# Last step of a four-layer streaming trunk: output projection planned without the wait for the down projection, and the last two chunks of the result stored in four parts

## The chip, the cores and the metric

The kernel runs on all 8 NeuronCores of one Trainium2 chip. Every core runs the same program on its own share of the batch (one prompt stream of 2,048 positions and four sample streams of 64), with the full set of weights. The metric is the device time in microseconds (us) of the slowest core. Before the change the median of three runs was 3126.24 us.

## The reference

Each of four layers computes, for both kinds of streams:

```
u = rms_norm(x, attn_norm_g) @ w_in                      # q, k, v, conv inputs, mem query
mix = concat[ rms_norm(windowed attention with sinks),   # 512 wide, 8 query heads, 2 kv heads
              rms_norm(short gated convolution),         # 256 wide
              rms_norm(cross attention to 256 memory tokens) ]   # 256 wide
h = x + mix @ w_out                                      # output projection, 1024 x 1024
gate, up = split(rms_norm(h, ffn_norm_g) @ w_gate_up)    # up projection, 1024 x 5632
y = h + (silu(gate) * up) @ w_down                       # down projection, 2816 x 1024
```

It returns y of both streams after the last layer, and per layer the last keys, values, convolution rows and memory keys and values.

## The kernel before

**Tiling.** A core's positions are cut into NG = 4 groups of T = 576 columns (512 of the prompt, 64 of one sample stream). Activations are kept transposed: the 1,024 features lie in 8 chunks of 128 partitions, the 576 columns along the free axis, in float32 for the residual stream (tile `x`, two chunks to a buffer) and bfloat16 for what is multiplied. A matmul covers half of the columns, H = 288, so a pair of accumulators fills two banks of one of four PSUM buffers (`ps`). Residual `x` is updated in place: the output projection and the down projection are each added to it by VectorE.

**Steps.** A step is one layer of one group. The 16 steps run in the order of `seq`: two groups take turns through the four layers, then the other two. The last step (s = 15) is layer 3 of group 3; the step before it is layer 3 of group 2. Groups are independent of each other but for what attention and convolution carry over from group to group within a layer.

**What a step is made of.** Each piece is a generator of operations, called a stream: `s_norm` (input norm into `xa`), `s_heads` and `s_conv` (input projection), `s_attn` (attention, and the norms of the three head groups into `mx`), `s_out` (output projection: 8 chunks of 16 matmuls that read `mx`, then the norm of h, again into `mx`), `s_up` (22 blocks of 32 matmuls that read `mx`, SiLU and product into `act`), `s_down` (8 chunks, each two halves of 22 matmuls that read `act`, each half followed by one add on VectorE, 128x288).

**What sets the order.** A planner, `Weave.run`, merges the streams at build time into one fixed order for each engine. It takes, of the operations that could come next, the one with the earliest start by its own costs, plus `LEAN` (100 ns) times the stream's `prio`; a lower `prio` goes first. The down projection of step s - 1 (`lead`, prio 2) is merged into the attention and output projection (prio 1 and 2.5) of step s. An operation of a later stream in the list is held back while an earlier stream has still to write a key that it names. `s_out` names with `hold` the chunk 7 of the previous group's x, which only the end of the previous down projection writes; it has no use for those data. After the merge the engines run their own lists in order and wait for each other by semaphores for real dependences only.

In all steps but the last there is more in the list: the first part of the next step (`front(s + 1)`). In the last step there is none.

**Weights** come from HBM on GpSimd's DMA queue, one tile a load, into nine buffers `w0` to `w8` (tensors `WA`, 128x2048 a tile, and `WD`, 128x1408). A load waits for the last matmul that reads the buffer's old tile, and is queued behind all loads before it.

**Stores of y** go out on SyncE's queue (SP in the rows): in the last layer, after every second chunk of the down projection, 576 KB with rows of 4,608 bytes.

Of the kernel before, what the change touches and what calls it, by code (L numbers as in the profile page):

```python
# [15 lines left out]
NG = 4  # L16
T = 576
TP = 512
H = 288
# [349 lines left out]
def build_program():  # L369
    nc = bass.Bass("TRN2", target_bir_lowering=False)  # L370
    L = DEPTH
# [4 lines left out]
    def dout(name, shape):  # L376
        return nc.dram_tensor(name, shape, F32, kind="ExternalOutput").ap()
# [12 lines left out]
    yT = dout("yT", [NG, 4, 128, 2 * T])  # L390
# [9 lines left out]
    with ExitStack() as es:  # L400
# [49 lines left out]
        def bk(v, b):  # L450
            return ("ps", v, b)

        def ub(v, b, n, p0=0, p1=128, c0=0):
            return lambda: U[v.idx][p0:p1, 512 * b + c0: 512 * b + c0 + n]
# [15 lines left out]
        def xc(g, c, n=1):  # L470

            v = xv[g][c // 2]
            return lambda: xp[v.idx][:, c % 2, :] if n == 1 else xp[v.idx][:]

        def xk(g, *cs):
            return [("x", xv[g][c // 2], c % 2, si) for c in cs for si in range(2)]
# [6 lines left out]
        def mk(c):  # L483
            return [("x", mv[c // 4], c // 2 % 2, si) for si in range(2)]
# [3 lines left out]
        def mm(out, lhsT, rhs, first, last, reads, wkey, n, inc, tp=None, cost=None):  # L488
            c = n / 2.4 + 2.5 if cost is None else cost
            if tp is None:  # L490
                fn = lambda e: e.matmul(real(out), real(lhsT), real(rhs), start=first, stop=last)  # L491
            else:
                fn = lambda e: e.matmul(real(out), real(lhsT), real(rhs), start=first, stop=last, tile_position=tp[0])  # L493
            return (fn, reads, [wkey], inc, c, None if tp is None else tp[1])
# [10 lines left out]
        def o_tt(out, a, b, op, n, reads, writes):  # L505
            return Op("dve", [(lambda e: e.tensor_tensor(out=real(out), in0=real(a), in1=real(b), op=op), reads, writes, True,  # L506
                               155 + 1.045 * n, None)])
# [15 lines left out]
        def o_dma(q, out, in_, sem, nbytes, row=1024, reads=(), writes=(), after=(), before=(), late=0.0):  # L523
            return Op(q, [(None, list(reads), list(writes), False, 530.0 if q == "pool" else 450.0, None)],
                      dma=(out, in_, sem, nbytes, row, late), after=after, before=before)

        def soon(op, ns=EVAC):

            op.lead = ns
            return op  # L530

        def o_pe(subs, after=(), before=()):
            return Op("pe", subs, after=after, before=before)
# [338 lines left out]
        def s_attn(g, l):  # L872

            yield from out_norm(l, 4, yb[:], [[("yb", c)] for c in range(2)])
            yield from swa_pair(g, l, 0)
            yield from swa_pair(g, l, 1)
            yield from mem_prompt(l, 0)
            yield from swa_pair(g, l, 2)
            yield from mem_prompt(l, 1)
            yield from swa_pair(g, l, 3)  # L880
            yield from mem_sample(l)
            yield from swa_sample(g, l)
            if g < NG - 1:
                yield o_cpy(kcar[l][:], kh[:, 384:512], 128, ["kh"], [("kcar", l)], 0.3)
                yield o_cpy(vcar[l][:], vtok[:, 3, :], 128, ["vtok"], [("vcar", l)], 0.3)
            yield from out_norm(l, 6, pb[:, :, 0:T], [[("pb", c)] for c in range(2)])
            yield from out_norm(l, 0, a_f[:], [["a"]] * 4)

        def s_out(g, l, hold):

            tiles = Tiles([WA[l, 9 + t] for t in range(4)])
            for c in range(8):
                if c % 2 == 0:
                    wv, wkey, loads = tiles.next(8)
                    yield from loads
                u = V("U")
                yield from gemm_unit(u, wv, wkey, 128 * (c % 2), mx, "mx", hold)
                o = lambda c=c: halves(xc(g, c)())
                yield soon(o_tt(o, u2(u, H), o, ALU.add, T, [bk(u, 0), bk(u, 1)] + xk(g, c), xk(g, c)))
            yield from xnorm(g, l, 8, mx, "mx")  # L900

        def s_up(g, l):
            tiles = Tiles([WA[l, 13 + j] for j in range(NJ)])
            for j in range(NJ):
                wv, wkey, loads = tiles.next(8)
                yield from loads
                ug, uu, s = V("U"), V("U"), V("rs")
                yield from gemm_unit(ug, wv, wkey, 0, mx, "mx")
                yield from gemm_unit(uu, wv, wkey, 128, mx, "mx")
                sgv = lambda s=s: halves(rsb[s.idx][:])  # L910
                yield o_act(sgv, u2(ug, H), AF.Silu, T, [bk(ug, 0), bk(ug, 1)], [("rs", s)])
                yield o_tt(halves(act[:, j, :]), u2(uu, H), sgv, ALU.mult, T, [bk(uu, 0), bk(uu, 1), ("rs", s)], [("act", j)])

        def s_down(g, l):
            tiles = Tiles([WD[l, h, c] for c in range(8) for h in range(2)])
            u = V("U")
            for c in range(8):
                w0, k0, l0 = tiles.next(11)
                w1, k1, l1 = tiles.next(11)
                yield from l0  # L920
                yield from l1
                wvs = ((w0, k0), (w1, k1))
                for si in range(2):
                    t0 = H * si
                    subs = [mm(ub(u, si, H), lambda k=k, wvs=wvs: wvs[k // 11][0]()[:, k % 11, :], act[:, k, t0:t0 + H], k == 0, k == NJ - 1,
                               [wvs[k // 11][1], ("act", k)], bk(u, si), H, k in (10, NJ - 1)) for k in range(NJ)]
                    for i in range(0, NJ, 6):
                        yield o_pe(subs[i:i + 6])
                    o = lambda c=c, t0=t0: xc(g, c)()[:, t0:t0 + H]
                    k1 = [xk(g, c)[si]]  # L930
                    yield soon(o_tt(o, ub(u, si, H), o, ALU.add, H, [bk(u, si)] + k1, k1))
                if l == L - 1 and c % 2:
                    yield o_dma("sp", yT[g, c // 2], xc(g, c - 1, 2), "st_y%d" % (c // 2), 589824, 4608, reads=xk(g, c - 1, c))

        def s_x(g, gate=(), late=0.0):
            for i in range(4):
                yield o_dma("sp", xc(g, 2 * i, 2), xT_in[g, i], ("ld_x%d", xv[g][i]), 589824, 4608, reads=gate,
                            writes=xk(g, 2 * i, 2 * i + 1), late=late)
# [77 lines left out]
        seq = [(2 * h + i, l) for h in range(2) for l in range(L) for i in range(2)]  # L1016
        n = len(seq)
# [17 lines left out]
        def front(s, gates=(), mark=None, cmark=None):  # L1035
            g, l = seq[s]
            return [Stream(s_norm(g, l), 12, 1.5), Stream(s_heads(g, l, gates, mark), 16, 3, U=2), Stream(s_conv(g, l, cmark), 12, 4, U=2)]
# [3 lines left out]
        lead = front(0, [xk(0, 4), mk(2)], None, "lc")  # L1041
        lead[2:2] = [Stream(s_memn(), 10, 1.8), Stream(s_mem(0), 16, 3.5, U=1)]
        lead += [Stream(s_x(1, [("lc", 2)], 1500.0), 8, 2), Stream(sinks(), 4, 3)]
        for s, (g, l) in enumerate(seq):
            hold = xk(seq[s - 1][0], 7) if s else ()
            at, ow, up = Stream(s_attn(g, l), 40, 1), Stream(s_out(g, l, hold), 16, 2.5, U=2), Stream(s_up(g, l), 12, 6, U=1)
            nxt = front(s + 1) if s + 1 < n else []
            more = []
            if s > 0 and seq[s - 1][1] == L - 1 and seq[s - 1][0] + 2 < NG:
                more = [Stream(s_x(seq[s - 1][0] + 2, late=3000.0), 8, 2)]  # L1050
            if s % 2 == 1 and l + 1 < L and s < 2 * L:
                more = [Stream(s_mem(l + 1), 16, 2, U=1)]
                if l + 2 == L:
                    for v in mv:
                        v.refs -= 1
            W.run(lead + more + [at, ow] + nxt + [up], lead + more + [at, ow] + nxt[:2], "exp")
            up.quota, up.prio = {}, 1
            dn = Stream(s_down(g, l), 10, 6, U=1)
            if l == L - 1:
                for v in xv[g]:  # L1060
                    v.refs -= 1
            cp = [Stream(copies(), 4, 9)] if s == 0 else []
            for st in nxt[2:]:
                st.prio = 0
            W.run([up] + nxt[2:] + cp + [dn], [up] + nxt[2:] + cp, "silu")
            dn.prio = 2
            lead = [dn]
# [148 lines left out]
```

How the kernel before makes its waits and increments, by code:

```python
    def replay(self, eng, e):  # L120
        for waits, fn, inc in self.prog[eng]:
            for sid, val in waits:
                e.wait_ge(self.semh(sid), val)
            if fn is None:
                continue
            ins = fn(e)
            if inc is not None:
                ins.then_inc(self.semh(inc[0]), inc[1])
```

## Time and profile before

| | |
|---|---|
| Runs | 3126.24, 3124.52, 3628.2 us; median 3126.24 |
| Profiled execution | 3127.66 us |
| Span of it, core 0 (the slowest) | 3126.1 us |
| Spans of the eight cores | 3115.6 to 3126.1 us |
| Mean granted TensorE clock | 0.994 to 0.997 |
| TensorE (PE) busy | 98% of the span |
| VectorE (DVE), ScalarE (ACT), GpSimd (POOL) busy | 42%, 40%, 15% |

The third run is one in which the chip was disturbed; it is compared with nothing. The span counts from the first to the last instruction of a core, the time of the execution also what lies around it. Busy shares are means over stages that differ: what the change is worth depends on one stretch of some 60 us near the end and on the last microseconds.

In the rows, PE is TensorE's matmul side. `mx,w` stands for matmuls of the output projection or of the up projection, `act,w` for those of the down projection, `sqs,ones` for the sums of squares of a norm. L491 and L493 are the helper's lines for matmuls, L500 and L567 those of ScalarE, L506 and L510 those of VectorE, L111 that of all DMAs, so tiles tell more than lines.

### The profile page before, as it was taken

The numbers are of one execution on the slowest core, as the hardware profiler recorded it, in microseconds if no ns is written. First come the engines' busy times: TensorE is split into PE (matmuls) and PEld (weight loads), VectorE is DVE, ScalarE is ACT, GpSimd is POOL, SyncE is SP. The second block draws the span as 40 slices with busy tenths as digits, with TensorE's granted clock in tenths as the row PEclk, the third lists the DMA queues.
The fourth block names the chain that finished last, engine by engine and source line by source line (L and its number), as shares of the span: only waits on it lengthen the run. The fifth ranks groups of instructions, "written<-read, shape, count | busy, mean of one in ns | idle before, by whom it ended". The sixth has DMA issues, their size and how long they took to land.

```text
span 3126.1 us, 64528 instructions; the slowest of 8 cores (3115.6 to 3126.1 us)
## 1 busy us (share of the span) xinstructions
PE 3071.5 (98%) x25368; PEld 2341.3 (75%) x25368; DVE 1315.1 (42%) x2362; ACT 1240.9 (40%) x1826; POOL 459.1 (15%) x860
## 2 busy tenths in 40 slices
PE   6999999999999999999999999999999999999999
PEld 3677778777787787877768777787877878777767
DVE  5626335263352634525244262543525345253321
ACT  6525344253442524435144351534425354352420
POOL 1111111111111111111111111111111111111111
PEclk9999999999999999999999999999999999999999
DMA  9687969789697896979989798796988969789775
GB/s 191 108 133 126 145 99 142 116 135 142 98 145 115 138 140 101 156 112 176 152 140 152 105 141 127 120 141 97 143 121 128 139 99 145 108 134 135 127 134 109
DMA packets 147910, 407.53 MB, mean 130 GB/s; under 512 B 28960, under 2 KB 41376, under 8 KB 147616
## 3 DMA queue, kind: packets, MB, share of 16 engines
q0 software_dynamic: 127360, 378.59, 80.5%
q1 hardware_dynamic: 20256, 24.82, 2.8%
q8 instruction: 209, 3.42, 0.4%
q14 instruction: 85, 0.70, 0.1%
HBM read 768.73 MB, written 14.20 MB: 250 GB/s over the span
## 4 chain that ended last, share of the span: by engine, by line
PE 95%; DMA 3%; DVE 1%; ACT 1%; issue 1%; SPq 0%; DVEq 0%; ACTq 0%
PE ps L491 90%; PE ps L493 5%; DMA o_mv<-rs 1%; DMA x<-xT 1%; DMA o_mk<-rs 0%; DVE xa L510 0%; DMA yT<-x 0%; DVE mx L510 0%; ACT sq L567 0%; DVE x L506 0%; ACT rs L500 0%; SPq L111 0%; ACT pT L500 0%; DVE sqs L506 0%; DVE rs L510 0%
## 5 line engine op out<-in xcount | busy, mean ns | idle before, releaser
L491 PE MATMUL ps<-mx,w 128*128 128x288 bf16 x13312 | 1650.4, 286 | 4.9 <-DVE mx L510 4.9
L491 PEld LDWEIGHTS ps<-mx,w 128*128 128x128 bf16 x13312 | 1303.5, 98 | 336.7 <-issue 7.5
L500 ACT ACTIVATE rs<-ps 128x576 f32<-128x576 f32 (+1 forms) x550 | 353.8, 646 | 1232.6 <-PE ps L491 1212.5
L491 PE MATMUL ps<-act,w 128*128 128x288 bf16 (+1 forms) x5648 | 738.6, 286 | 0.2 <-ACT pT L500 0.2
L506 DVE TENSOR_TENSOR act<-ps,rs 128x576 bf16<-128x576 f32 x352 | 266.8, 758 | 1041.7 <-PE ps L491 1041.7
L491 PEld LDWEIGHTS ps<-act,w 128*128 128x128 bf16 x5648 | 535.7, 98 | 197.1 <-issue 66.7
L111 POOL DMA_DIRECT2D w<-WA x536 | 284.1, 531 | 1717.5 <-PE ps L491 1684.8
L491 PE MATMUL ps<-xa,w 128*128 128x288 bf16 x3328 | 451.8, 289 | 4.0 <-DVE xa L510 3.0
L491 PEld LDWEIGHTS ps<-xa,w 128*128 128x128 bf16 x3328 | 327.8, 99 | 94.4 <-issue 9.2
L506 DVE TENSOR_TENSOR x<-ps,x 128x288 f32<-128x288 f32 (+1 forms) x384 | 212.6, 554 | 236.1 <-PE ps L491 233.8
L111 POOL DMA_DIRECT2D w<-WD x256 | 135.3, 529 | 919.2 <-PE ps L491 798.7
L567 ACT ACTIVATE sq<-x 128x1152 f32<-128x1152 f32 x128 | 146.9, 1159 | 301.7 <-DVE x L506 238.9
L500 ACT ACTIVATE pT<-ps 128x1024 bf16<-128x1024 f32 (+2 forms) x224 | 193.1, 911 | 66.5 <-PE ps L493 66.3
L506 DVE TENSOR_TENSOR sqs<-sq 128x576 bf16<-128x576 f32 x192 | 143.3, 754 | 80.6 <-ACT sq L567 51.2
L500 ACT ACTIVATE rs<-rs 128x576 f32<-128x576 f32 (+1 forms) x198 | 133.0, 674 | 10.5 <-ACT rs L500 0.4
L500 ACT ACTIVATE den<-den 128x512 f32<-128x512 f32 (+2 forms) x208 | 113.3, 567 | 57.0 <-DVE den L506 49.4
L510 DVE SCALAR_TENSOR_TENSOR mx<-x,gtab_sb,rs 128x576 bf16<-128x576 f32 x128 | 94.8, 813 | 48.2 <-ACT rs L500 48.2
L510 DVE SCALAR_TENSOR_TENSOR xa<-x,gtab_sb,rs 128x576 bf16<-128x576 f32 x128 | 99.2, 811 | 11.3 <-ACT rs L500 9.2
L491 PE MATMUL ps<-sqs,ones 128*128 128x288 bf16 (+1 forms) x392 | 79.1, 294 | 24.8 <-DVE sqs L506 22.0
L510 DVE SCALAR_TENSOR_TENSOR uq<-uq,gtab_sb,rs 128x576 bf16<-128x576 bf16 x96 | 77.2, 815 | 48.3 <-ACT rs L500 48.1
L498 ACT ACTIVATE uq<-ps 128x576 bf16<-128x576 f32 x128 | 82.6, 646 | 34.6 <-PE ps L491 33.0
L506 DVE TENSOR_TENSOR den<-ps,esink 128x512 f32<-128x512 f32 (+1 forms) x80 | 50.9, 636 | 84.2 <-PE ps L493 84.1
(102 smaller groups left out, 1242.8 us busy)
## 6 DMA issues: line engine op xcount, KB each, us to landing
w<-WA POOLq DMA_DIRECT2D x536, 512.0 KB, 9.0
w<-WD POOLq DMA_DIRECT2D x256, 352.0 KB, 5.3
x<-xT SPq DMA_DIRECT2D x16, 576.0 KB, 10.9
yT<-x SPq DMA_DIRECT2D x16, 576.0 KB, 8.8
mkcTs<-mkcT POOLq DMA_DIRECT2D x16, 128.0 KB, 7.1
mvcs<-mvc POOLq DMA_DIRECT2D x16, 128.0 KB, 7.7
x<-memT SPq DMA_DIRECT2D x4, 256.0 KB, 11.2
o_mk<-rs SPq DMA_DIRECT2D x6, 128.0 KB, 10.5
```

The source lines that it names most:

```text
L111: self.prog[q].append((waits, lambda e, o=out, i=in_: e.dma_start(out=o, in_=i), (sem, 16)))
L491: fn = lambda e: e.matmul(real(out), real(lhsT), real(rhs), start=first, stop=last)
L493: fn = lambda e: e.matmul(real(out), real(lhsT), real(rhs), start=first, stop=last, tile_position=tp[0])
L498: fn = lambda e: e.activation(out=real(out), in_=real(in_), func=func)
L500: fn = lambda e: e.activation(out=real(out), in_=real(in_), func=func, scale=scale, bias=bias)
L506: return Op("dve", [(lambda e: e.tensor_tensor(out=real(out), in0=real(a), in1=real(b), op=op), reads, writes, True, 155 + 1.045 * n, None)])
L510: return Op("dve", [(lambda e: e.scalar_tensor_tensor(out=real(out), in0=real(a), scalar=s, in1=real(b), op0=ALU.mult, op1=op1), list(read ...
L567: yield Op("act", [(lambda e: e.activation(out=sq[q.idx][:], in_=real(src), func=AF.Square), keys, [("sq", q)], True, 200 + 0.833 * 2 * T, ...
```

## The change

Two edits, both in what the planner is given:

```diff
@@ -929,7 +929,12 @@
                     yield soon(o_tt(o, ub(u, si, H), o, ALU.add, H, [bk(u, si)] + k1, k1))
-                if l == L - 1 and c % 2:
+                if l == L - 1 and c >= 6 and g == NG - 1:
+                    for si in range(2):
+                        t0 = H * si
+                        yield o_dma("sp", yT[g, 3, :, T * (c - 6) + t0:T * (c - 6) + t0 + H], lambda c=c, t0=t0: xc(g, c)()[:, t0:t0 + H],
+                                    "st_z%d" % (2 * (c - 6) + si), 147456, reads=[xk(g, c)[si]])
+                elif l == L - 1 and c % 2:
                     yield o_dma("sp", yT[g, c // 2], xc(g, c - 1, 2), "st_y%d" % (c // 2), 589824, 4608, reads=xk(g, c - 1, c))
@@ -1042,7 +1047,9 @@
         for s, (g, l) in enumerate(seq):
-            hold = xk(seq[s - 1][0], 7) if s else ()
+            hold = xk(seq[s - 1][0], 7) if 0 < s < n - 1 else ()
+            if s == n - 1:
+                lead[0].prio = 3.0
             at, ow, up = Stream(s_attn(g, l), 40, 1), Stream(s_out(g, l, hold), 16, 2.5, U=2), Stream(s_up(g, l), 12, 6, U=1)
```

In the last step `s_out` has no `hold`, and the down projection that is merged with it has prio 3.0 instead of 2, behind the output projection's 2.5. The last two chunks of y of the last group are stored in four parts of 144 KB with rows of 1,152 bytes, each as soon as its own add is done; the other stores stay. The number of matmuls and of all other instructions stays the same, but for three more stores.

**TensorE around the last step's output projection** (`mx,w` x128). Before:

```order
L491 MATMUL ps<-sqs,ones 128x288 x2
L491 MATMUL ps<-act,w 128x288 x114
L491 MATMUL ps<-mx,w 128x288 x128
L491 MATMUL ps<-sqs,ones 128x288 x8
L491 MATMUL ps<-mx,w 128x288 x704
L491 MATMUL ps<-act,w 128x288 x352
```

And with the change, from the same place on (ahead of the first row stand, from the last matmul that reads weight buffer w8 on, 26 more: 2 `sqs,ones`, 22 `act,w` and 2 `sqs,ones`):

```order
L491 MATMUL ps<-act,w 128x288 x12
L491 MATMUL ps<-sqs,ones 128x288 x2
L491 MATMUL ps<-act,w 128x288 x50
L491 MATMUL ps<-mx,w 128x288 x128
L491 MATMUL ps<-act,w 128x288 x4
L491 MATMUL ps<-sqs,ones 128x288 x4
L491 MATMUL ps<-act,w 128x288 x12
L491 MATMUL ps<-sqs,ones 128x288 x2
L491 MATMUL ps<-act,w 128x288 x6
L491 MATMUL ps<-sqs,ones 128x288 x2
L491 MATMUL ps<-act,w 128x288 x70
L491 MATMUL ps<-mx,w 128x288 x704
```

Of the down projection's matmuls 92 (4 + 12 + 6 + 70) have moved from ahead of the output projection to behind it, in between and after the eight `sqs,ones` of the norm. Further up, between the last value matmuls of the first memory attention unit and the last of the attention, 88 `act,w` matmuls are left of 132.

**VectorE at the norm of h** (`x<-ps,x` 128x576 is an add of the output projection, 128x288 one of the down projection, `sqs<-sq` the norm's sums, `mx<-x` the normalized chunks). Before:

```order
L506 TENSOR_TENSOR x<-ps,x 128x576
L506 TENSOR_TENSOR sqs<-sq 128x576
L506 TENSOR_TENSOR x<-ps,x 128x576 x2
L506 TENSOR_TENSOR sqs<-sq 128x576 x2
L510 SCALAR_TENSOR_TENSOR mx<-x,gtab_sb,rs 128x576 x8
L506 TENSOR_TENSOR act<-ps,rs 128x576 x22
```

With the change:

```order
L506 TENSOR_TENSOR x<-ps,x 128x576 x2
L506 TENSOR_TENSOR x<-ps,x 128x288
L506 TENSOR_TENSOR sqs<-sq 128x576 x2
L506 TENSOR_TENSOR x<-ps,x 128x288
L510 SCALAR_TENSOR_TENSOR mx<-x,gtab_sb,rs 128x576 x2
L506 TENSOR_TENSOR x<-ps,x 128x288
L510 SCALAR_TENSOR_TENSOR mx<-x,gtab_sb,rs 128x576 x3
L506 TENSOR_TENSOR x<-ps,x 128x288
L510 SCALAR_TENSOR_TENSOR mx<-x,gtab_sb,rs 128x576 x3
L506 TENSOR_TENSOR x<-ps,x 128x288
L506 TENSOR_TENSOR act<-ps,rs 128x576 x22
```

Five adds of the down projection now stand between the norm's steps, four of them ahead of its last chunks.

**GpSimd's weight loads that follow the four tiles of the output projection** (which are in w8, w4, w1 and w5, as before). Before:

```order
L111 DMA w7<-WA 128x2048
L111 DMA w2<-WA 128x2048
L111 DMA w0<-WA 128x2048
L111 DMA w6<-WA 128x2048
L111 DMA w3<-WA 128x2048
L111 DMA w8<-WA 128x2048
```

With the change:

```order
L111 DMA w8<-WA 128x2048
L111 DMA w4<-WA 128x2048
L111 DMA w1<-WA 128x2048
L111 DMA w5<-WA 128x2048
L111 DMA w7<-WA 128x2048
L111 DMA w2<-WA 128x2048
```

The first four tiles of the up projection now go into the buffers that the output projection frees. The loads ahead of these, those of the output projection among them, have kept their buffers and their places.

## Rows read from the trace of the kernel before

**Rows 1.** the page, part 4: the chain that ended last, by engine

```profile
PE 95%; DMA 3%; DVE 1%; ACT 1%; issue 1%; SPq 0%; DVEq 0%; ACTq 0%
```

**Rows 2.** waits of PE, 2880 to 3100 us: who, us in total, times, longest

```profile
PE ps L491 <- DVE mx L510: 4.9, 8, 2.6
PE ps L491 <- DVE sqs L506: 2.3, 2, 1.2
```

**Rows 3.** timeline of PE: start us, us, instruction [idle before]

```profile
2949.87 14.13 PE L491 MATMUL ps<-act,w 128*128 128x288 bf16 x114
2963.84 15.84 PE L491 MATMUL ps<-mx,w 128*128 128x288 bf16 x128
...
2986.11 0.40 PE L491 MATMUL ps<-mx,w 128*128 128x288 bf16 x1 [2.59 <-DVE mx L510]
...
2991.21 87.97 PE L491 MATMUL ps<-mx,w 128*128 128x288 bf16 x697 [0.33 <-DVE mx L510]
3079.02 43.28 PE L491 MATMUL ps<-act,w 128*128 128x288 bf16 x352
```

**Rows 4.** 2 us windows: PE, PEld, DVE, ACT, POOL busy, PEclk, DMA share, GB/s

```profile
2978.00:2980.00 2.00, 2.00 (x18) 1.49 (x16) 0.80 (x2) 0.00 (x0) 0.00 (x0) 1.00 0.99 150
...
2982.00:2984.00 2.00, 0.64 (x2) 0.14 (x2) 0.73 (x1) 0.39 (x1) 0.00 (x0) 0.63 1.00 154
...
2992.00:2994.00 2.00, 2.00 (x10) 1.21 (x9) 0.00 (x0) 0.39 (x1) 0.00 (x0) 0.50 0.12 23
...
2996.00:2998.00 2.00, 2.00 (x17) 1.56 (x16) 0.76 (x1) 0.00 (x0) 0.53 (x1) 0.95 0.00 0
```

**Rows 5.** chain of waits, 2975 to 3000 us: start us, us, what

```profile
2979.79 0.77 DVE x L506
...
2980.64 1.17 ACT sq L567
...
2985.88 5.20 DVE mx L510 x7
```

**Rows 6.** spans and mean granted clock of two cores

```profile
core 0: 3126.1 us, clock 0.994
core 1: 3124.7 us, clock 0.995
```

**Rows 7.** timeline of PE on core 1, its last group

```profile
3077.64 43.28 PE L491 MATMUL ps<-act,w 128*128 128x288 bf16 x352
```

**Rows 8.** 20 us windows, columns as in Rows 4

```profile
2920.00:2940.00 20.00, 20.00 (x177) 12.51 (x178) 8.32 (x21) 13.31 (x21) 2.34 (x5) 1.00 0.71 118
...
2960.00:2980.00 20.00, 20.00 (x165) 15.87 (x163) 7.76 (x12) 3.38 (x3) 2.64 (x5) 1.00 1.02 187
```

**Rows 9.** the page, part 5: ScalarE's exponentials, busy us, mean ns

```profile
L500 ACT ACTIVATE pT<-ps 128x1024 bf16<-128x1024 f32 (+2 forms) x224 | 193.1, 911 | 66.5 <-PE ps L493 66.3
```

**Rows 10.** timeline of POOL: two weight loads, start us, us

```profile
2941.59 0.53 POOL L111 DMA_DIRECT2D w<-WA  x1 [1.28 <-PE ps L491]
2946.54 0.53 POOL L111 DMA_DIRECT2D w<-WA  x1 [4.42 <-PE ps L491]
```

**Rows 11.** landing of weight loads issued 2941 to 2953, then 2960 to 2980

```profile
DMA to landing us min/median/max: 7.7/8.9/9.9
...
DMA to landing us min/median/max: 14.6/15.9/16.4
```

**Rows 12.** timeline of DVE: the last add

```profile
3122.41 0.46 DVE L506 TENSOR_TENSOR x<-ps,x 128x288 f32<-128x288 f32 x1 [2.17 <-PE ps L491]
```

**Rows 13.** 0.5 us windows at the end, columns as in Rows 4

```profile
3123.40:3123.90 0.50, 0.00 (x0) 0.00 (x0) 0.00 (x0) 0.00 (x0) 0.00 (x0) 1.00 0.35 138
3123.90:3124.40 0.50, 0.00 (x0) 0.00 (x0) 0.00 (x0) 0.00 (x0) 0.00 (x0) 1.00 1.01 415
...
3124.90:3125.40 0.50, 0.00 (x0) 0.00 (x0) 0.00 (x0) 0.00 (x0) 0.00 (x0) 1.00 0.60 231
```

**Rows 14.** landing of the last store of yT

```profile
DMA to landing us min/median/max: 2.9/2.9/2.9
```

## The prediction

> **What bounds the kernel now.** I read the chain of waits first. TensorE carries 95% of it [rows 1], so only two things can shorten the program: time in which TensorE stands still or runs slowly, and the stretch after its last matmul. Next I asked who TensorE waits for in the stretch that the change touches. The list has two lines only, 7.2 us in ten waits, all on VectorE and all around one place [rows 2]. The timeline of TensorE says where: after the 128 matmuls of the last step's output projection come the 8 of the norm's sum, and then the up projection starts with seven single matmuls 0.73 us apart, each behind one more normalized chunk, before it runs freely at 2991.21 [rows 3] (of the seven one row stands). Nothing else of that core's work was left to put there, since the down projection of the step before was already finished ahead of the output projection (114 matmuls in one piece, then the 128).
>
> How much does the gap cost? Full speed is 0.1225 us a matmul: 114 matmuls between 2949.87 and 2963.84. From the start of the output projection (2963.84) to the start of the last down projection (3079.02) lie 115.18 us, and they hold 128 + 8 + 704 = 840 matmuls, worth 102.9 us. So **12.3 us** are lost, more than the 7.2 us of waits. The granted clock explains part of the rest: it falls from 1.00 to 0.50 (2.4 to 1.2 GHz) in the window from 2982, after TensorE had done next to nothing for some 3 us, and it is back at 1.00 only within the window from 2996 [rows 4]. From 2991.2 to 2996.2 TensorE is busy all the time at half speed: 2.5 us lost. The remaining 2.6 us are the single matmuls, which take 0.40 us each with nothing behind them, against 0.1225 in a stream, about ten times.
>
> The time is that of the slowest core. Core 1 is 1.4 us shorter than core 0 [rows 6]; its output projection starts at 2963.84 too and its last down projection at 3077.64 [rows 7], so its gap costs 113.80 - 102.9 = 10.9 us. No other core is above it in span.
>
> **The change, part by part.** *The hold goes.* The plan now gives the last step's output projection without waiting for the last write of the down projection. In the new order 92 down matmuls (4 + 12 + 6 + 70), which used to run ahead of the output projection, stand between it and the up projection, with the 8 of the norm's sum among them: 100 x 0.1225 = 12.25 us of cover. What has to fit under it is the chain of the norm [rows 5]: from the last add of the output projection (2979.79) over square, sum and the two activations to the last of eight normalized chunks (5.20 us for seven of them, done at 2991.08), 11.3 us. VectorE now has four down adds of 0.46 us [rows 12] between these steps: 11.3 + 1.8 = 13.1 us at worst. The first chunk is there some 5 us before its matmul, and the last one is wanted seven matmuls after the first, at 12.25 + 0.86 = 13.1 us. So all of it is hidden, with no more than 0.2 us of wait at the last chunk. With TensorE never idle the clock has no reason to fall. Saved: 12.3 us on core 0, 10.9 on core 1; added: 0.2.
>
> *The down matmuls that moved are missed elsewhere.* The attention of the last step is woven into the same down projection. Between the same two points of it stood 132 down matmuls, now 88: 44 x 0.1225 = 5.4 us less to cover ScalarE's exponentials, in a stretch that lasted 23.3 us. ScalarE is busy 13.3 of 20 us there [rows 8], so 15.5 us of work meet a stretch of 17.9: tight, but not over. VectorE has 8.3 of 20. Lower bound of the cost 0. Upper bound: in each of the five attention units in that stretch one exponential lies bare, 0.91 us [rows 9], 4.6 us in all. I take 0.3, near the lower end, because TensorE shows no wait at all in this stretch now.
>
> *Weights.* GpSimd's queue loads one weight tile at a time into nine buffers, each behind the last matmul that reads the buffer. The four tiles of the output projection keep their places in that queue, but are wanted 11.3 us earlier. From the last matmul that reads buffer w8 to the first of the output projection are now 26 + 12 + 2 + 50 = 90 matmuls, 11.0 us; for its second tile (w4) 1 + 2 + 50 + 32 = 85, 10.4 us. The loads were issued at 2941.59 and 2946.54 [rows 10], and the four of them landed after 7.7 to 9.9 us [rows 11]. So none is late, with 0.5 us to spare even if the worst of the four falls on the second tile. I cost it at 0. The cover here is a DMA queue with room: in the stretch after it the engines are full (share 1.02 in [rows 8]) and landings reach 16.4 us [rows 11]. The new order eases this, as the first up tiles now wait for output projection tiles to be used, and go out 4 us apart. They have five tiles' use, nearly 20 us, until the next is wanted. Two of the four stores of group 2's result (576 KB each, the same engines) now come after the output projection's start instead of before it; the same bytes at a time with nothing urgent: 0.
>
> *The last stores in four parts.* Behind the last matmul stand one add of 0.46 us (3122.41) [rows 12] and a store of 576 KB, 2.9 us to landing [rows 14]. Its bytes move from about 3123.75 to 3125.2, 1.45 us, at around 400 GB/s [rows 13]. Of the four parts of 144 KB only the last is behind the last add, the one before it is issued 22 matmuls earlier, 2.7 us, and is out of the way. A quarter of the bytes: 1.45 x 3/4 = 1.1 us at best. A row is now 1,152 bytes rather than 4,608; if short rows ran at half rate, 0.7 us would be left. I take **-1.0**. At worst nothing is gained, or an SP issue (0.33 us) is added.
>
> The Trainium skill, "DMA: Bandwidth & Descriptors", section on the anatomy of one DMA, prices a DMA at a fixed 2.0 us plus its bytes at 436 GB/s, and in its section on bandwidth warns against small ones. By that the last part would take 2.34 us, an estimate from the page, against the 2.9 measured for the whole: -0.6 instead of -1.0, and the total would be 0.4 us higher.
>
> **Sum.** Core 0: 3126.1 - 12.3 + 0.2 + 0.3 - 1.0 = 3113.3. Core 1: 3124.7 - 10.9 + 0.2 + 0.3 - 1.0 = 3113.3. The profiled execution took 3127.66 us, 1.56 more than its span, so it would be 3114.9. The median of the runs, 3126.24, lies 1.4 below the profiled one: **3113.5 us**, 0.4% less than before.
>
> **Rivals.**
> *A: the gap is filled, but attention loses its cover.* For it: the 5.4 us taken away, ScalarE at 15.5 of 17.9. Against: the planner spreads the units, and no wait now. Time at the upper bound: 3113.5 + 4.6 = 3118.
> *B, the slower one: the output projection waits for its weights, and the clock falls again.* The place is the first matmul of its first or second tile. TensorE waits there for a landing of more than 10.4 us; all down matmuls behind it in order wait too. At the 16.4 us seen later the wait is 6.0 us, and a half clock for the 13.7 us seen in [rows 4] would cost 6.9 more on a busy engine: 12.9, the whole gain. From a landing of some 16.3 us on the change is a loss; at 20 us it is 9.6 + 6.9 - 12.8 = 3.7 above before, 3130. Against it: the engines are not yet full when these loads go out.
> *C: the fill does not reach.* The plan puts the matmuls there, but a down add on VectorE that waits for its matmuls holds up the norm's chunks behind it, and these hold TensorE. Half of the gap would come back with the slow clock: 3113.5 + 6 = 3120. Against: the adds that wait longest stand behind chunks that are already made.
> *D: the short stores bring nothing or cost 1 us* (rows a quarter as long, three more issues): 3114.5 to 3115.5.
>
> **Numbers.** Forecast 0.76, A 0.11, B 0.03, C 0.04, D 0.06. The range: down to 3110, as the lowest of the runs shown is 1.7 below the median and the small waits may be none; up to 3120, which takes in A, D and most of C. B is left out. A difference of under 2% (62 us) is what a measurement of this kernel can't tell from no change; no case here comes near it on either side, since the whole gap and tail are 15 us. So faster by over 2% 0.01, within 2% 0.97, slower by over 2% 0.02, the last for a disturbance of the clock that rows here do not show.
>
> **What the next profile would show.** The list of TensorE's waits in the last 250 us is empty or under 1 us. In the timeline the 128 matmuls of the output projection start near 2952.5 on core 0 and are followed by groups of down matmuls, then the up projection in one piece, with no single matmuls. The granted clock stays at 1.00 through this stretch. The last down projection starts near 3067 on cores 0 and 1. The last store lands in about 1.9 us after its issue. I am wrong if single matmuls 0.73 us apart come back (C), if a wait on a load or on ScalarE stands before or inside the output projection (B, A), or if the time between the last add and the end of the span is not about 1 us shorter (D).

## Result and profile after

The changed kernel takes 3116.18 us, median of 8 runs, beside 3191.52 for the kernel before in its 8. The two medians can't be compared, because in 4 of the 8 runs before and 3 of the 8 after, as in 3 of the 10 with the closing waits moved and 1 of the 2 at priority 12 (3720.07 us), the cores of one die ran slowly at a lower granted clock, down to 0.81. Over the other runs (3113.82 to 3116.63 after, 3124.52 to 3126.59 before) the ratio is **0.9968, interval 0.9953 to 0.9982**: 10.0 us less, 5.6 to 14.7. The forecast was 12.7 us less (0.9959). It is faster, by far less than 2%; by a yardstick of 2% the two kernels are the same. The profiled execution took 3114.71 us, where 3114.9 was forecast, with a span of 3113.2, where 3113.3 was forecast. The slowest core is now core 3.

The timeline of TensorE on that core around the output projection answers to [rows 3]:

```profile
2925.18 1.04 PE L493 MATMUL ps<-pT,vtok 128*64 128x512 bf16 x4
...
2941.16 0.41 PE L491 MATMUL ps<-sqs,ones 128*128 128x288 bf16 x2
...
2946.05 6.29 PE L491 MATMUL ps<-act,w 128*128 128x288 bf16 x50
2952.18 15.84 PE L491 MATMUL ps<-mx,w 128*128 128x288 bf16 x128
2967.86 0.65 PE L491 MATMUL ps<-act,w 128*128 128x288 bf16 x4
2968.35 0.65 PE L491 MATMUL ps<-sqs,ones 128*128 128x288 bf16 x4
...
2971.53 8.74 PE L491 MATMUL ps<-act,w 128*128 128x288 bf16 x70
2980.11 86.40 PE L491 MATMUL ps<-mx,w 128*128 128x288 bf16 x704
3066.35 43.28 PE L491 MATMUL ps<-act,w 128*128 128x288 bf16 x352
```

No row carries an idle time, and the up projection is one piece of 704 instead of seven single matmuls and 697. From the start of the output projection to that of the last down projection are 114.17 us: 932 matmuls (840 and the 92 that moved) at 0.1225, with nothing lost. The list of TensorE's waits from 2800 us on, [rows 2] of before, is empty on all eight cores. On core 0 the output projection starts at 2951.14 and the last down projection at 3065.31, where near 2952.5 and 3067 were forecast.

The 20 us windows of the same core answer to [rows 8], with the same columns; 2 us windows where before the clock fell are to be read against [rows 4]:

```profile
2920.00:2940.00 20.00, 19.95 (x179) 12.08 (x177) 8.49 (x22) 14.35 (x24) 2.11 (x4) 1.00 0.66 116
2940.00:2960.00 20.00, 20.00 (x164) 15.82 (x163) 10.98 (x17) 5.54 (x9) 3.17 (x6) 1.00 0.91 166
2960.00:2980.00 20.00, 20.00 (x166) 15.96 (x164) 13.87 (x21) 5.88 (x6) 3.69 (x7) 1.00 0.89 159
2980.00:3000.00 20.00, 20.00 (x166) 15.98 (x164) 3.81 (x6) 4.54 (x6) 2.64 (x5) 1.00 1.03 176
```

```profile
2968.00:2970.00 2.00, 2.00 (x19) 1.60 (x17) 1.79 (x3) 1.02 (x1) 1.05 (x2) 1.00 0.96 152
...
2982.00:2984.00 2.00, 2.00 (x18) 1.61 (x17) 0.00 (x0) 1.68 (x2) 0.00 (x0) 1.00 1.03 113
```

TensorE is busy 19.95 to 20.0 of 20 us at a granted clock of 1.00; VectorE does the norm beside it (13.87 us busy in the third window).

The weight loads of the output projection answer to [rows 10] and [rows 11]. From GpSimd's timeline, and the landing that the trace gives for each of these two tiles:

```profile
2941.74 0.53 POOL L111 DMA_DIRECT2D w<-WA  x1 [0.82 <-PE ps L491]
2946.39 0.53 POOL L111 DMA_DIRECT2D w<-WA  x1 [4.12 <-PE ps L491]
...
DMA to landing us min/median/max: 9.0/9.0/9.0
...
DMA to landing us min/median/max: 8.6/8.6/8.6
```

The first tile is there at 2950.7, 1.4 us before its matmul at 2952.18. The second is there at 2955.0, and its first matmul, 32 later, at 2956.1: 1.1 us to spare.

On core 4 the second tile was late, though no list of waits shows it:

```profile
2949.93 16.15 PE L491 MATMUL ps<-mx,w 128*128 128x288 bf16 x128
...
2944.14 0.53 POOL L111 DMA_DIRECT2D w<-WA  x1 [4.12 <-PE ps L491]
...
DMA to landing us min/median/max: 9.8/9.8/9.8
```

It landed at 2944.14 + 9.8 = 2953.9, and its first matmul was due at 2949.93 + 32 x 0.1225 = 2953.85. The 128 matmuls take 16.15 us there instead of 15.84, and the stretch 114.48 instead of 114.17: 0.3 us lost, at a granted clock that stays at 1.00.

The end of the program answers to [rows 12] and [rows 14]: the last add, the last store, its landing, and then the waits with which SyncE's queue closes the program (47 instructions on L123, their first and last start at the right).

```profile
3109.74 0.46 DVE L506 TENSOR_TENSOR x<-ps,x 128x288 f32<-128x288 f32 x1 [2.17 <-PE ps L491]
...
L111 SPq DMA_DIRECT2D yT<-x x1: 333/333/333, 3110.3 to 3110.3; - x1
DMA to landing us min/median/max: 1.8/1.8/1.8
...
L123 SPq EVENT_SEMAPHORE  x47: 17/17/17, 3110.2 to 3112.9; - x47
```

In the kernel before, on core 0:

```profile
L123 SPq EVENT_SEMAPHORE  x43: 17/17/17, 3122.9 to 3125.8; - x43
```

The store has landed at 3112.1, but the list of waits runs on to 3112.9. One of the 47 stands ahead of the store; the 46 behind it start after its issue (3110.27 + 0.33) and take 2.3 us, some 0.05 us each; 17 of them start after the landing. So the end did not come 1.0 us earlier relative to the last add, only 0.2: the tail, from the start of the last add to the end of the span, went from 3.6 to 3.4 us (on core 0 from 3.7 to 3.4).

### The profile page after: what moved, and what is told of

The parts are those of the page before. It is cut to its first block, busy times and chain, and to the rows that moved or that the text cites. A ratio compares the mean times of both kernels' runs of the same rounds, so it can differ in the third digit from the quotient of the medians.

```text
span 3113.2 us, 64537 instructions; the slowest of 8 cores (3102.6 to 3113.2 us)
## 1 busy us (share of the span) xinstructions
PE 3065.1 (98%) x25368; PEld 2339.1 (75%) x25368; DVE 1314.6 (42%) x2362; ACT 1242.5 (40%) x1826; POOL 459.3 (15%) x860
## 3 DMA queue, kind: packets, MB, share of 16 engines
q8 instruction: 209, 3.42, 0.4%
## 4 chain that ended last, share of the span: by engine, by line
PE 95%; DMA 3%; DVE 1%; ACT 1%; issue 1%; SPq 0%; DVEq 0%; ACTq 0%
PE ps L491 90%; PE ps L493 5%; DMA o_mv<-rs 2%; DMA x<-xT 1%; DVE xa L510 0%; DMA yT<-x 0%; ACT rs L500 0%; ACT pT L500 0%; ACT sq L567 0%; DVE x L506 0%; DVE sqs L506 0%; SPq L111 0%; DVE rs L510 0%; ACT den L500 0%; DVE den L506 0%
## 5 line engine op out<-in xcount | busy, mean ns | idle before, releaser
L500 ACT ACTIVATE rs<-rs 128x576 f32<-128x576 f32 (+1 forms) x198 | 133.4, 676 | 10.4 <-ACT rs L500 0.4
## 6 DMA issues: line engine op xcount, KB each, us to landing
x<-memT SPq DMA_DIRECT2D x4, 256.0 KB, 10.5
```

The source lines that it names most:

```text
L500: fn = lambda e: e.activation(out=real(out), in_=real(in_), func=func, scale=scale, bias=bias)
```

## Where the time went, core by core

Since the slowest core is another one, I compare pieces within each core: the last step, from its first attention matmul (`uq,kcar`) to the start of the last down projection, and the tail.

| | before, cores 0 to 7 | after |
|---|---|---|
| attention to last down projection, us | 170.14 to 171.53 (core 0 171.53, core 1 170.14) | 159.65 (core 4 159.97) |
| output projection to last down projection | 113.80 to 115.18, 840 matmuls | 114.17 (core 4 114.48), 932 matmuls |
| tail | 3.6 (core 0 3.7) | 3.4 |
| last store's landing | 2.8 to 2.9 | 1.7 to 1.8 |

Core 0 gains 11.88 us in the last step and 0.3 in the tail, 12.2 in all. It is the core with the most to gain: core 1 gains 10.5 in the last step, and the mean of the eight is 11.2, with 0.2 in the tail. The spans of the cores in one run differ by 10 us for reasons that lie ahead of this step: its output projection starts between 2954.5 and 2963.8 us before and between 2941.6 and 2952.2 after. Two kernels' slowest cores therefore differ by more or less than what the edit does to each core, and the interval of the ratio is that wide. What spreads the cores, and differently in each run, I did not follow.

## Experiments

Each kernel ran on all eight cores. Where one run is given, its verdict rests on the pieces above and not on the total. Where the gap is gone these pieces repeat within 0.1 us on most cores; where it is there they differ by up to 1.4 us from core to core and from run to run.

**The plan alone.** The kernel before with only the second hunk of the change:

```diff
-            hold = xk(seq[s - 1][0], 7) if s else ()
+            hold = xk(seq[s - 1][0], 7) if 0 < s < n - 1 else ()
+            if s == n - 1:
+                lead[0].prio = 3.0
```

> The kernel before with the planning edit alone (no hold in the last step, down projection at prio 3.0); the stores stay whole. My theory (the gap after the output projection is covered by 92 down matmuls): no single matmuls, no wait of TensorE after 2,900 us, clock 1.00 there, 932 matmuls between the start of the output projection and the last down projection in 114.2 us on every core; the end of the program as before, 3.6 to 3.7 us from the start of the last add to the end of the span. Rival (part of the saving came from the store of y or from less crowded DMA queues at the end): 0.5 us or more of the gap is left, or the up projection is not in one piece. Time: about 0.2 us above the changed kernel, 3114 to 3117.

Measured: 3114.05 us; last step 159.65 us (core 6 159.73) and no wait of TensorE in the list of any core; tail 3.6, landing 2.8 (core 6 3.8 and 3.0). The plan brings everything but 0.2 us.

**The hold gone, but the priority left at 2.** The changed kernel without the priority:

```diff
             hold = xk(seq[s - 1][0], 7) if 0 < s < n - 1 else ()
-            if s == n - 1:
-                lead[0].prio = 3.0
```

> The changed kernel with the down projection's prio left at 2: the hold is gone, nothing else of the plan is touched. The engines' lists come out the same as before but for the stores. My theory (what counts is only where the down matmuls stand): the gap is there in full, 113.8 to 115.2 us for 840 matmuls, the clock falls to 0.50, and the whole time is that of before, 3124 to 3128, less 0.2 for the last stores. Rival (the hold itself costs something at run time, as a wait): shorter than 3120. The end: 3.4 us from the last add to the end, if the four stores are all that matters there.

Measured: 3124.92 us. The waits are those of before to the tenth, last step 170.2 to 171.3, tail 3.4:

```profile
PE ps L491 <- DVE mx L510: 4.9, 8, 2.6
PE ps L491 <- DVE sqs L506: 2.3, 2, 1.2
```

The planner still puts all of the down projection ahead: its list of TensorE's work is the one of before. So this run is also that of the four stores alone, and they bring 0.2 us.

**The priority, with the hold.** The changed kernel with the hold put back:

```diff
-            hold = xk(seq[s - 1][0], 7) if 0 < s < n - 1 else ()
+            hold = xk(seq[s - 1][0], 7) if s else ()
             if s == n - 1:
                 lead[0].prio = 3.0
```

> The changed kernel with the hold put back and prio 3.0 kept: 16 matmuls of the output projection move ahead of the last 92 of the down projection, the other 112 stay behind them, and the norm of h follows with nothing to cover it. My theory: the gap is there in full, 10.9 to 12.3 us; from the start of the last step's attention to the last down projection 170.5 to 172 us, 0.4 more than before for the thinner cover of attention. Rival (the weaker priority alone brings the gain): 160 to 165 us.

Measured: 3124.22 us; waits 4.9 and 2.3 again, last step 170.5 to 171.9. The 92 matmuls do move, but behind the first 16 of the output projection, ahead of its other 112: the hold keeps them away from the norm. Of the plan's two edits, neither is worth anything without the other.

**The closing waits ahead of the last stores.** In the changed kernel `finish` puts SyncE's waits on every semaphore behind its last store. Here those on other semaphores stand ahead of the four last stores, and only the stores' own behind them:

```diff
-    def finish(self):
-        waits = [(s, self.dcnt[s]) for s in sorted(self.dcnt) if self.dcnt[s] > 0]
-        self.prog["sp"].append((waits, None, None))
+    def finish(self, late):
+        waits = [(s, self.dcnt[s]) for s in sorted(self.dcnt) if self.dcnt[s] > 0 and s not in late]
+        sp, k = self.prog["sp"], len(late)
+        self.prog["sp"] = sp[:-k] + [(waits, None, None)] + sp[-k:] + [([(s, self.dcnt[s]) for s in late], None, None)]
...
-        S.finish()
+        S.finish(["st_z%d" % i for i in range(4)])
```

> The changed kernel, with SyncE's closing list of waits split: all semaphores but those of the four last stores are waited for before these stores are issued, the four after them. Theory S (the end of the changed kernel is bound by SyncE's own 46 waits, some 0.049 us each, 2.2 us after the last store is issued, while the store lands after 1.8): the last wait now ends when the last store lands, so from the start of the last add to the end 2.6 to 2.8 us instead of 3.4, 0.7 us less. Rival D (the short rows or a fixed cost of a store set the end): it stays at 3.4. Against the kernel before the ratio should be 0.996 to 0.9965; 0.7 us more can't be seen in it, only in the traces.

Measured: 3115.50 us, median of 10 runs (seven of them between 3112.93 and 3115.95), ratio to the kernel before 0.9951, interval 0.9923 to 0.9978. That ratio counts a run of 3153.85 us of the kernel before; without it the ratio of the means is 0.9961. Last step 159.65 (core 4 159.86); tail 2.6 on all cores. The span is 3111.4; of the last store on its slowest core:

```profile
L111 SPq DMA_DIRECT2D yT<-x x1: 333/333/333, 3109.4 to 3109.4; - x1
DMA to landing us min/median/max: 1.7/1.7/1.7
```

Issue plus landing, 3109.4 + 1.7 = 3111.1, is now where the last wait stands, 0.3 us ahead of the end. In the changed kernel the landing lies 1.1 us ahead of it. This is the best version; that it beats the changed kernel is shown by the tails (3.4 against 2.6 us), not by the ratios, whose intervals overlap.

**The same with whole stores.** The kernel of the first experiment, with the waits ahead of its last store:

```diff
-        S.finish()
+        S.finish(["st_y3"])
```

> As e1 (planning edit, whole stores), with the list split the same way around the last store. Theory S: in the kernel before the list (40 waits) ended 0.5 us ahead of the store's landing, so whole stores gain nothing from the split: 3.6 us from the start of the last add to the end. The difference to e4 is then the price of the three quarters of the bytes that no longer stand behind the last add, 0.9 to 1.1 us (my estimate was 1.0). Rival: the list cost something before too, then it is 3.3 or less.

Measured: 3113.89 us, tail 3.6, landing 2.8. The four kernels (the first row's left one is that of the plan alone) make a table of typical tails in us:

| | waits behind the last store | waits ahead of it |
|---|---|---|
| whole stores | 3.62 | 3.63 |
| in four parts | 3.42 | 2.58 |

A whole store lands 2.8 us after its issue, and by then the list is through (42 waits at 0.05, some 2.1 us, that start 0.4 us after the issue), so it costs nothing there. A quarter lands in 1.8, and then the list sets the end. Out of its way the parts bring 1.05 us, which was the estimate of 1.0.

**The gap kept busy.** How much of the 12.3 us is the norm's chain, and what the slow clock and single matmuls? In the kernel before, 64 matmuls whose results nobody reads go into the gap: 8 and 8 between the norm's sums, 20 ahead of the up projection, 4 behind each of its first seven matmuls.

```diff
+        pe = S.prog["pe"]
+        g0 = len(pe) - 352 - 704
+
+        def warm(i, k):
+            fn = lambda e: e.matmul(U[i][:, 0:H], ones1024[:], xa[:, 0, 0:H], start=True, stop=True)
+            return [([], fn, None)] * k
+        new = pe[:g0 - 4] + warm(0, 8) + pe[g0 - 4:g0 - 2] + warm(3, 8) + pe[g0 - 2:g0] + warm(3, 20)
+        for j in range(7):
+            new += [pe[g0 + j]] + warm(3, 4)
+        S.prog["pe"] = new + pe[g0 + 7:]
```

> The kernel before, with matmuls that nobody reads put into the gap: 8 between the second and third sum of the norm, 8 between the third and fourth, 20 before the first up matmul, 4 after each of the first seven (64 in all, 128x288, into accumulators that are free). They add work and leave all else alone. Theory C (12.3 us of gap on core 0 are 7.2 of waits, 2.5 of half clock after it and 2.6 of single matmuls): the clock stays at 1.00, the chain of the norm is as long as before, and from the start of the output projection to the last down projection are 112.2 to 112.7 us on every core instead of 113.8 to 115.2, all cores alike. Rival (the clock costs nothing of its own, the gap is the norm's chain alone): 113.8 to 115.2 as before, or more by what the added matmuls delay.

Measured: 3120.14 us. The granted clock stays at 1.00 in the gap, and output projection to last down projection take 112.51 to 112.53 us on all eight cores (113.80 to 115.18 before). Core 1, timeline of TensorE (L1074 are the added matmuls):

```profile
2984.55 0.28 PE L491 MATMUL ps<-mx,w 128*128 128x288 bf16 x1
2984.67 0.65 PE L1074 MATMUL ps<-xa,ones 128*128 128x288 bf16 x4
2985.28 0.28 PE L491 MATMUL ps<-mx,w 128*128 128x288 bf16 x1
2985.40 0.65 PE L1074 MATMUL ps<-xa,ones 128*128 128x288 bf16 x4
2986.01 85.54 PE L491 MATMUL ps<-mx,w 128*128 128x288 bf16 x697
```

The step from one single matmul to the next is 0.73 us as before, the pace of VectorE's chunks. So the gap is 112.52 - 102.9 = 9.6 us of the norm's chain on every core, and 1.3 to 2.7 us of slow clock and restart. Cores 0 and 1, which I had costed at 12.3 and 10.9 us, differ in this second part alone: in the kernel before, the granted clock is back at 1.00 within the window from 2996 us on core 0, and within that from 2992 on core 1. It belongs to the run as much as to the core: with the same lists, in the run with the hold gone and priority 2, core 0 took 113.89 us instead of 115.18, and core 1 took 114.52 instead of 113.80.

**The priority overdone.** Moved matmuls are missed in the attention. How near is that?

```diff
-                lead[0].prio = 3.0
+                lead[0].prio = 12.0
```

> The changed kernel with prio 12.0 instead of 3.0 for the down projection in the last step: it is used in attention only where nothing else can go; 132 of its matmuls then stand in one piece ahead of the output projection and some 120 behind it. Rival A of the prediction taken to its end (attention needs this cover): TensorE waits for ScalarE and VectorE in attention, in a dozen places of 0.3 to 1.4 us, 8 us or more in all, the clock may fall on top, and from the start of attention to the last down projection it is 168 to 185 us instead of 159.65. If attention needs no cover of down matmuls, it stays at 160 to 162.

Measured: 3136.02 us, last step 179.6 to 184.2 us, 20 to 24.5 above the changed kernel. Waits of TensorE on core 7 from 2880 us on:

```profile
PE ps L491 <- DMA w<-WA: 3.8, 1, 3.8
PE ps L491 <- DVE sqs L506: 2.8, 5, 0.9
PE ps L493 <- ACT pT L500: 1.9, 4, 0.7
PE ps L491 <- ACT pT L500: 1.4, 1, 1.4
```

and its windows, with PEclk as the third number from the right:

```profile
2900.00:2920.00 20.00, 16.85 (x102) 8.24 (x99) 8.16 (x18) 13.45 (x18) 1.06 (x2) 0.83 0.32 52
2920.00:2940.00 20.00, 16.68 (x127) 9.12 (x126) 8.57 (x21) 14.28 (x25) 1.06 (x2) 0.91 0.27 37
...
2960.00:2980.00 20.00, 16.18 (x119) 12.17 (x118) 5.82 (x9) 2.27 (x3) 2.06 (x4) 0.91 0.76 151
```

Both rivals A and B come true at once. With fewer down matmuls in the attention, TensorE is busy for 16.7 to 16.9 of 20 us there and its granted clock drops. Right ahead of the output projection stand 94 down matmuls in one piece instead of 50, and a load waits for the one that reads its buffer: on core 7 the first tile's load goes out at 2955.25, only 5.6 us before TensorE is at the output projection (2960.8), where in the changed kernel these are 10.4. So the weights are 2.6 to 5.4 us late on the eight cores. The waits in the full list sum to 13.6 us on this core; the rest, which I did not split, holds the lower clock and single matmuls.

**One weight buffer fewer.** The changed kernel with eight buffers instead of nine makes each load wait for a later matmul:

```diff
-NW = 9
+NW = 8
```

> The changed kernel with 8 weight buffers instead of 9. This is rival B brought about on purpose: the first tile of the output projection can be loaded only 53 matmuls (6.5 us) before its use instead of 90 (11.0 us), where its landing took 9.0 us. If loads land as they do now, TensorE waits 2 to 3 us there, and the stretch from the start of attention to the last down projection is 162 to 163 us; if this one wait brings the clock to half, up to 166 to 169. If B is no danger at all (landings as short as 5.5 us where the queue is quiet), it stays at 159.65 to 160. The rest of the program may lose too, so the whole time tells little.

Measured: 3114.36 us. TensorE waits for a load once, ahead of the output projection, 0.4, 0.6, 2.7, 0.6, 1.7, 1.6, 0.7 and 3.1 us on cores 0 to 7; the 2 to 3 us expected came on two cores only. The last step is longer by just the wait on seven cores (160.01 on core 0, 162.65 on core 7), and by 3.9 us on core 2, where the clock fell. The two cores with the longest waits, core 2 first, then core 7; 2 us windows, PEclk as the third number from the right:

```profile
2948.00:2950.00 2.00, 0.00 (x0) 0.00 (x0) 0.00 (x0) 0.00 (x0) 0.08 (x1) 0.98 1.11 162
2950.00:2952.00 2.00, 1.46 (x7) 0.98 (x8) 0.00 (x0) 0.00 (x0) 0.00 (x0) 0.50 0.98 184
2952.00:2954.00 2.00, 2.00 (x13) 1.33 (x12) 0.00 (x0) 0.00 (x0) 0.00 (x0) 0.67 0.95 190
```

```profile
2950.00:2952.00 2.00, 1.33 (x11) 1.10 (x12) 0.00 (x0) 0.00 (x0) 0.00 (x0) 1.00 0.96 190
2952.00:2954.00 2.00, 2.00 (x19) 1.58 (x17) 0.76 (x1) 0.00 (x0) 0.00 (x0) 1.00 0.90 180
```

So rival B is one buffer away, as a small cost. It hardly shows in the total: cores 2 and 7 were some 2.5 us ahead of cores 1 and 4 when they reached this step (2902.47 and 2902.19 against 2904.96 and 2904.42), and core 2 ends as the slowest by only 0.4. The list of closing waits is one shorter here, as there is one buffer less, and the tail is 3.37 us on the eight cores instead of 3.42: one wait of 0.05.

## Where the prediction was right, and the step that failed

What makes the gap, and what closes it, was predicted rightly and is shown by the runs. The step that failed is the term of -1.0 for the stores in four parts: it took the landing of the last store for what ends the program, and what ended it was the list of closing waits behind the store. The tail fell by 0.2 us. The saving from the gap was of the right kind, but it was sized on one core in one run, and that was the core with the most to gain.

- **The gap**, 12.3 us on core 0 and 10.9 on core 1: right for these two cores in that run. All of it is gone, on every core, and by the change in the plan alone. But the mean of the eight cores was 11.6, and the sum took the largest, since core 0 was the slowest core and had the largest gap too. Which core has the largest changes from run to run (core 3, 114.98 us, in the run with the hold gone and priority 2), so 12.3 was the top of what this term brings and not its middle. My split of it was not right in its last part: 2.6 us were put down to single matmuls, but with the clock kept at 1.00 the single matmuls cost nothing of their own, as VectorE's chunks pace them. The split is 9.6 us of chain and 2.7 of slow clock and restart on core 0.
- **The cover behind it**: right, and better than the 0.2 us of wait that I left for the last chunk; no core shows any.
- **The attention**, 0.3 us: right in size. From the attention's first matmul to the output projection core 0 needs 45.48 us after 56.35; the 92 matmuls are worth 11.27 of the 10.87 saved, so 0.4 were lost. It shows in a row without an idle time: on core 3 four value matmuls take 1.04 us at 2925.18 where such a row takes 0.62 otherwise. The weights of the second of them are loaded at 2925.60, just behind the last of four small instructions of VectorE that clear parts of pT (MEMSET, 0.17 us from 2925.32); that these hold it is what the times suggest, and no run tested it. Rival A was close to nothing here, and real at priority 12.
- **The weights**, 0: right on seven cores, 0.3 us on core 4. The two tiles had 1.4 and 1.1 us to spare on core 3. The margin of the second tile was smaller than I had it: I allowed 10.4 us from the last matmul that reads its buffer, but from the start of the load's issue to its use are 9.7 on every core, and in the runs where TensorE waits for a load its matmul starts some 0.2 us after the landing. With the worst landing shown, 9.9, that is 0.4 us too late, and not 0.5 to spare. Rival B's price was too high: I took 6.9 us of slow clock behind a wait of 6.0; behind a wait of 2.7 us core 2 lost 1.3, behind one of 3.1 core 7 lost none (both with eight buffers), and behind the longest at priority 12, 5.4 us on core 6, the next 32 matmuls took 6.1 us instead of 3.9.
- **The granted clock**: right, 1.00 throughout; rivals C and with it the slow clock did not come.
- **The stores in four parts**, -1.0: this term failed, -0.2 measured (-0.3 on core 0). I read the time of the store's bytes correctly: the landing fell from 2.9 to 1.8 us (1.9 forecast). But I took the landing for what ends the program and left out what stands behind the store in its own queue, the closing waits, which I had not looked at; the page shows them nowhere as busy. That is rival D by another mechanism. The Trainium skill's estimate that I had set beside it, 2.34 us for a landing of 144 KB ("DMA: Bandwidth & Descriptors", the anatomy of one DMA, whose fit is for transfers that GpSimd issues, while SyncE issues these), is not what these runs show: 1.7 to 1.8, and 2.8 to 2.9 for 576 KB, where its sum gives 3.35. The difference of 1.0 between the two sizes agrees with it. I had set its 2.34 for the part against the 2.9 measured for the whole; the -0.6 that came of this mixed the two.
- **Sum**: core 0 gained 12.2 in these pieces instead of 12.8, the mean core 11.4, and the time of the slowest 10.0 (5.6 to 14.7). The profiled span, 3113.2 against 3113.3, agrees more closely than the terms do, and that is luck: which core is slowest and how late it reaches the last step change between runs.

## What to carry to other kernels

A wait of a fast engine for a chain on others is filled by work that is ready and due later, and it takes two things: nothing that holds the work apart, and a priority that lets it come late; then ask of the place it is taken from, and of the loads of what now comes earlier, how much room is left. To shorten what ends a program, list everything behind the last transfer in its queue as well: a landing that gets shorter uncovers the next thing. Compare pieces inside one core where the slowest core changes from run to run, and size a saving by all the cores: the slowest one may be the slowest because it loses most at the place that is mended. An empty list of waits does not show that nothing is late; a row that takes longer than its like does.

## What was not expected of the hardware

Waits on semaphores that have already been reached cost SyncE's queue some 0.05 us each here (46 in 2.3 us), though each record has a duration of 17 ns. A stop of 2.7 us took the granted clock of one core to 0.50 for what followed, and one of 3.1 us left that of another at 1.00, in the same run and at the same instruction.
